# The roots of two late query norms move from ScalarE to VectorE and GpSimd

## Chip, cores and metric

One Trainium2 chip, a program on all 8 cores; each core computes one batch entry, and nothing is exchanged between the cores. The metric is the device time of the slowest core in microseconds.

## What is computed

One mixer layer over 2048 latent tokens and 256 context tokens, D_MODEL 1024. The part that matters here is the query path of the multi-head latent attention:

```python
def _rms_norm(t, g):
    tf = t.astype(jnp.float32)
    y = tf * lax.rsqrt(jnp.mean(jnp.square(tf), axis=-1, keepdims=True) + RMS_EPS)
    return (y * g.astype(jnp.float32)).astype(t.dtype)

def _mla_q(cq, q_norm_g, w_uq):                      # cq: 256 channels per token
    q = _rms_norm(cq, q_norm_g) @ w_uq
    q = q.reshape(cq.shape[:-1] + (MLA_HEADS, QK_NOPE + QK_ROPE))
    return q[..., :QK_NOPE], q[..., QK_NOPE:]

def _mla_attend(qn, qr, kn, kr, v):
    scale = (QK_NOPE + QK_ROPE) ** -0.5
    s = jnp.einsum('bqhd,bkhd->bhqk', qn, kn) + jnp.einsum('bqhd,bkd->bhqk', qr, kr)
    p = jax.nn.softmax(s.astype(jnp.float32) * scale, axis=-1).astype(v.dtype)
    return jnp.einsum('bhqk,bkhd->bqhd', p, v)
```

Beside it run a gated short convolution, two SiLU gates, two output projections, a sigmoid merge, an output projection and a layer norm.

## The kernel before

The program has four stages, each written as one function per engine: modulation and the compressed projections (`..._0`), attention (`..._1`), the remaining input projections with the convolution and the SiLU gates (`..._2`), and the merge, the output projection and the layer norm (`..._3`). Every engine runs its own list in order; semaphores with constant counts tie them together.

**Attention.** The queries are cut in four chunks of 512 tokens and the 8 heads in two groups of four, which gives 8 "quads"; each quad runs over 18 key tiles of 128 keys. So there are NK = 144 key tiles (called tile 0 to 143 here) and two steps per tile (`STEPS`), of two heads each. For tile k TensorE issues, in this order (`tensor_1`): the scores of step 2k+2, one part of a "fill", the scores of step 2k+3, and the sums of tile k (the denominator with a matrix of ones, then two halves of the values). ScalarE takes one exponential of 128x1024 per step (L813). A score group waits for the exponential two steps before, as there are two score buffers. At the end of a quad (tiles 17, 35, 53, 71, ...) VectorE copies the denominator and the two sums out of PSUM (`sums_out`, L1009), and the next quad's sums wait for these copies.

**Fills** (`FILL_ORDER`) are other matmul work put into attention by hand, in units: `cq` (the compressed queries of a chunk, 8 passes in four tiles), `q` (query products, one tile), `sq` (the sum of squares for a query norm, one tile), `k` and `v` (last keys and values), `xc`, `cc`, `bc` (products for the convolution). All fills use a single PSUM bank, `fill_ps`: the next unit waits until the one before has been read (`fill_free`). Nearly every reader is VectorE (`fill_out`), which runs through the tiles in order and at each does, in this order: the output of a unit that ends there, the quad's copies, a square (`SQUARE_AT`), a norm (`NORM_AT`), convolution terms (`CONV_AT`), the reciprocals and products of a finished quad (`ATTEND_AT`, `attend`, L1016 and L1020), and terms of the gate vector (`GATE_AT`, `gate_term`, L989).

**The late query norms.** Chunks 2 and 3 of the queries are normalised during attention. For chunk 2 the unit `sq20` sums the squares at tile 26, for chunk 3 `sq30` at tile 72. In the kernel before, ScalarE reads the bank: after the exponential of step 54 (146) a logarithm with scale 1/256 and the epsilon as bias (L819), after step 55 (147) an exponential with scale -0.5 (L824); the result is the tile `rs_f`. VectorE multiplies the two halves of `cq_f` by it (`late_cq`, L977) at tile 32 (78). The products of chunk 2 are used from unit `q20` at tile 60, those of chunk 3 from `q30` at tile 92; `cq_f` is written again by `cq30` at tile 59. The unit after `sq20` is `xc01` (tile 27), the one after `sq30` is `q24` (tile 73).

At tile 25 VectorE has the gate terms 3 and 4 after the output of `cc00`, at tile 32 terms 5 and 6, at tile 35 the output of `cc01` (followed by a fill at tile 36), the quad's copies and term 7; at tile 73 the reciprocals and products of quad 3, at tile 77 the output of `bc01` (followed by a fill at tile 78).

**GpSimd** casts weight blocks 4 to 14 from float32 to bfloat16 during attention (`w_cast`, L305), in order. Block 6 arrives after the gate terms' rows in the same three staging buffers, which SP fills in order (`stream_dma`, L294); cast 8 waits for the fill of tile 65, cast 10 for that of tile 55, cast 11 for that of tile 125. In the last stage GpSimd raises a 128x1 variance to the power -0.5 (L1246) and adds the layer norm's bias (L1248), while VectorE merges (L1389).

Of the kernel before, what the change touches and what calls it, by code (L numbers as in the profile page):

```python
# [7 lines left out]
AF = mybir.ActivationFunctionType  # L8
ALU = mybir.AluOpType
# [6 lines left out]
RMS_EPS = 1e-6  # L16
# [14 lines left out]
FILLS, FILL_PARTS, FILL_END = [], {}, {}  # L31
# [8 lines left out]
    FILL_END[_k - 1] = len(FILLS)  # L40
    FILLS.append((_what, int(_name[-2]), int(_name[-1])))
FILL_AT = {unit: r for r, unit in enumerate(FILLS)}
FILL_BY_DVE = [sum({"sq": 0, "k": 2}.get(unit[0], 1) for unit in FILLS[:r + 1]) for r in range(len(FILLS))]
SQ_END = {FILLS[r][1]: k for k, r in FILL_END.items() if FILLS[r][0] == "sq"}
LOG_AT = {2 * k + 2: n for n, k in SQ_END.items()}
ROOT_AT = {2 * k + 3: n for n, k in SQ_END.items()}

SQUARE_AT = {3: ("cq", 2, 0), 20: ("cq", 2, 1), 59: ("cq", 3, 0), 65: ("cq", 3, 1)}
NORM_AT = {32: 2, 78: 3}  # L50
CONV_AT = {55: ((0, 0), (0, 1)), 61: ((0, 2),), 117: ((1, 0), (1, 1)), 121: ((1, 2),)}
ATTEND_AT = {21: (0, 0, 4), 40: (1, 0, 4), 55: (2, 0, 1), 61: (2, 1, 4), 73: (3, 0, 4), 93: (4, 0, 4), 113: (5, 0, 4),
             129: (6, 0, 4)}
# [46 lines left out]
def build_program():  # L100
# [23 lines left out]
    sp, act, pool, pe, dve = nc.sync, nc.scalar, nc.gpsimd, nc.tensor, nc.vector  # L124
    sem = nc.alloc_semaphore

    def sb(name, at, shape, dt):

        return nc.alloc_sbuf_tensor_at(name, list(shape), dt, offset=SBUF0 + at)
# [45 lines left out]
    s_fmm = sem("fill_product")  # L175
    s_fe = sem("fill_by_dve")
    s_fsq = sem("late_squares_by_dve")
    s_fln = sem("late_logs_by_act")
    s_frs = sem("late_rstd_by_act")
    s_fcq = sem("late_cqn_by_dve")  # L180
    s_cv = sem("early_conv_by_dve")
    s_u0 = sem("u_ends")
# [23 lines left out]
    def bank(i):  # L206
        return P[i // 2][:, (i % 2) * 512:(i % 2 + 1) * 512]
# [7 lines left out]
    consts = sb("consts", 2 * KB + 128, [128, 8], F32)  # L215
# [16 lines left out]
    def w_by_act(k):  # L232
        return k < 4 or k >= 15
# [24 lines left out]
    def fill_free(r, product=False):  # L258

        if product:  # L260
            return s_fmm, r + 1
        if FILLS[r][0] == "sq":
            return s_fln, FILLS[r][1] - 1
        return s_fe, FILL_BY_DVE[r]

    def w_used_count(k):

        if k < 4:
            return px_count_sem(k) if k < 2 else fill_free(FILL_AT["cq", 3, k - 2], True)
        if k < 10:  # L270
            return s_fmm, FILL_AT[("xc", "cc", "bc")[(k - 4) % 3], (k - 4) // 3, 3] + 1
        return s_d1mm, 4 * (k - 10) + 4
# [23 lines left out]
    def w_cast(k):  # L296
        e = act if w_by_act(k) else pool
        u = STREAM_AT["w", k]
        e.wait_ge(s_wst[u % 3], 16 * (u // 3 + 1))
        if k >= 5:  # L300
            e.wait_ge(*w_used_count(k - 5))
        if w_by_act(k):
            act.copy(out=wbf[k % 5][:], in_=wst[u % 3][:]).then_inc(s_wca, 1)  # L303
        else:
            pool.tensor_copy(out=wbf[k % 5][:], in_=wst[u % 3][:]).then_inc(s_wcp, 1)  # L305
# [21 lines left out]
    def tab_q(n, h):  # L327
        return tabq[n % 2][:, 0:512] if h % 2 else tabq[n % 2][:, 512:1024]

    def tabq_dma(n):  # L330
        if n == 2:
            sp.wait_ge(s_uqe, 8)
        elif n == 3:
            sp.wait_ge(*fill_free(FILL_AT["q", 1, 7]))
        sp.dma_start(out=tabq[n % 2][0:64, 0:512], in_=tabq_d[n]).then_inc(s_tq[n], 16)
        sp.dma_start(out=tabq[n % 2][64:128, 512:1024], in_=tabq_d[n]).then_inc(s_tq[n], 16)
# [446 lines left out]
    rs_f = sb("rs_f", 162 * KB, [128, 512], F32)  # L783
    ones_f = sb("ones_f", 0, [128, 128], F32)
    Sps, num, den_ps, fill_ps = P[0:2], (bank(4), bank(5)), bank(6), bank(7)

    def fill_used(unit):

        return fill_free(FILL_AT[unit])  # L790
# [9 lines left out]
    def gpsimd_1():  # L800
        pool.wait_ge(s_modtp, 1)
        pool.memset(ones_f[:], 1.0).then_inc(s_onesf, 1)
        pool.wait_ge(s_hxd, 12)
        pool.wait_ge(s_hxp, 28)
        pool.memset(u[:, 0:1], 0.0).then_inc(s_u0, 1)
        pool.memset(u[:, NTOK + 1:NTOK + 2], 0.0).then_inc(s_u0, 1)
        for k in range(4, 15):
            w_cast(k)

    def scalar_1():  # L810
        for i, (k, p) in enumerate(STEPS):
            act.wait_ge(s_qk, i + 1)
            act.activation(out=pt[i % 4][:], in_=Sps[(i + 1) % 2][:], func=AF.Exp, scale=SM_SCALE).then_inc(s_exp, 1)  # L813
            if i in LOG_AT:
                n = LOG_AT[i]
                act.wait_ge(s_fmm, FILL_AT["sq", n, 0] + 1)
                if n == 3:
                    act.wait_ge(s_fcq, 2)
                act.activation(out=rs_f[:], in_=fill_ps, func=AF.Ln, bias=consts[:, 0:1],  # L819
                               scale=1.0 / 256.0).then_inc(s_fln, 1)  # L820
            if i in ROOT_AT:
                n = ROOT_AT[i]
                act.wait_ge(s_fln, n - 1)
                act.activation(out=rs_f[:], in_=rs_f[:], func=AF.Exp, scale=-0.5).then_inc(s_frs, 1)  # L824
        for hf in range(2):
            act.wait_ge(s_gmm, 1)
            act.copy(out=gate_bc[:, hf * 512:(hf + 1) * 512], in_=bank(2 + hf)).then_inc(s_gbc, 1)
# [109 lines left out]
    def vector_1():  # L937
        def fill_out(r):
            what, a, b = FILLS[r]
            if what == "sq":  # L940
                return
            dve.wait_ge(s_fmm, r + 1)
            if what == "cq":
                if a == 3:
                    dve.wait_ge(s_fcq, 2)
                dve.tensor_copy(out=cq_f[b][:], in_=fill_ps).then_inc(s_fe, 1)
            elif what == "k":
                k0 = KCH[4][0]
                dve.tensor_copy(out=kT[0:64, 2 * b, k0:k0 + 512], in_=fill_ps[0:64, :]).then_inc(s_fe, 1)
                dve.tensor_copy(out=kT[64:128, 2 * b + 1, k0:k0 + 512], in_=fill_ps[64:128, :]).then_inc(s_fe, 1)  # L950
            elif what == "v":
                dve.tensor_copy(out=vals[:, 14 + b, :], in_=fill_ps).then_inc(s_fe, 1)
            elif what == "q":
                if b == 0:
                    dve.wait_ge(s_tq[a], 32)
                dve.tensor_tensor(out=qT[:, a % 2, b, :], in0=fill_ps, in1=tab_q(a, b), op=ALU.mult).then_inc(s_fe, 1)
            elif what == "xc":
                dve.tensor_copy(out=u[:, 1 + b * 512:1 + (b + 1) * 512], in_=fill_ps).then_inc(s_fe, 1)
            elif what == "cc":
                dve.wait_ge(*fill_used(("xc", a, b)))  # L960
                dve.tensor_tensor(out=u[:, 1 + b * 512:1 + (b + 1) * 512], in0=fill_ps,
                                  in1=u[:, 1 + b * 512:1 + (b + 1) * 512], op=ALU.mult).then_inc(s_fe, 1)
            else:
                dve.wait_ge(s_cv, 3 * a + 3)
                dve.tensor_tensor(out=vcv[a][:, b * 512:(b + 1) * 512], in0=fill_ps, in1=vcv[a][:, b * 512:(b + 1) * 512],
                                  op=ALU.mult).then_inc(s_fe, 1)

        def square(unit):
            b = unit[2]
            dve.wait_ge(*fill_used(unit))  # L970
            dve.tensor_tensor(out=sq_f[b][:], in0=cq_f[b][:], in1=cq_f[b][:], op=ALU.mult).then_inc(s_fsq, 1)

        def late_cq(n):

            dve.wait_ge(s_frs, n - 1)
            for h in range(2):
                dve.tensor_tensor(out=cqn[:, h, n * 512:(n + 1) * 512], in0=cq_f[h][:], in1=rs_f[:],  # L977
                                  op=ALU.mult).then_inc(s_fcq, 1)
# [44 lines left out]
        for k in range(NK):  # L1023
# [5 lines left out]
            if k in SQUARE_AT:  # L1029
                square(SQUARE_AT[k])  # L1030
            if k in NORM_AT:
                late_cq(NORM_AT[k])
            for j, t in CONV_AT.get(k, ()):
# [10 lines left out]
    def join_1(e):  # L1044
        e.wait_ge(s_att, 16)

    sync_1(), gpsimd_1(), scalar_1(), tensor_1(), vector_1()

# [73 lines left out]
    def tensor_2():  # L1123
        for r in range(56):
# [5 lines left out]
            elif r == 3:  # L1130
                pe.wait_ge(s_fe, FILL_BY_DVE[-1])
            elif r in (4, 5):
# [9 lines left out]
    def vector_2():  # L1142
        for j in range(2):
# [17 lines left out]
            for n in range(4):  # L1161
# [3 lines left out]
                                  op=ALU.mult).then_inc(s_d1d, 1)  # L1165
        dve.wait_ge(s_fe, FILL_BY_DVE[-1])
        dve.wait_ge(s_d1d, 22)
# [343 lines left out]
```

## Time and profile before

| | us |
|---|---|
| median of 3 runs | 715.85 |
| lowest and highest | 714.76, 716.79 |
| the profiled execution, its own time | 715.41 |
| its span on the slowest core (core 5) | 714.3 |
| spans of all cores | 710.3 to 714.3 |
| busy: TensorE, ScalarE, VectorE, GpSimd | 664.4, 418.4, 341.8, 151.1 |
| mean granted clock of TensorE, all cores | 0.985 to 0.996 |

The median counts the whole run; the span is from the first to the last instruction of one core, 1.1 us less than the same execution's own time. Attention reaches from about 95 to 387 us of the span; from there to 705 us TensorE works without gaps that show in the chain of waits.

### The profile page before, as it was taken

The page shows a single profiled execution, that of the slowest core. Times are in us where ns is not written, and L with a number is a line of the kernel's source. Part 1 is how long each engine was busy: PE and PEld are TensorE (multiplying, and loading weights), DVE is VectorE, ACT ScalarE, POOL GpSimd, SP SyncE. Part 2 cuts the span into 40 slices and gives each one's busy share as a digit, 9 for nine tenths or more (in the row PEclk, how much of TensorE's full clock was granted, in tenths as well). Part 3 has the DMA queues.
Part 4 walks back from the last instruction along what each step waited for, and adds up shares of the span by engine and source line. Part 5 has one row for each costly group of instructions (what it writes and reads, how often), then busy time and mean ns, then how long its engine had stood idle before and what let it go on. Part 6 is the DMA issues. An engine that isn't in the chain of part 4 may idle for free.

```text
span 714.3 us, 17518 instructions; the slowest of 8 cores (710.3 to 714.3 us)
## 1 busy us (share of the span) xinstructions
PE 664.4 (93%) x6879; PEld 309.2 (43%) x6879; DVE 341.8 (48%) x443; ACT 418.4 (59%) x502; POOL 151.1 (21%) x120
## 2 busy tenths in 40 slices
PE   3558879999999999999999999999999999999994
PEld 0123334545445555555544444444444444444442
DVE  0044534455536422426333656444435755665568
ACT  1037579999999999999997224433221222222125
POOL 1027410000001000000100334417302232233236
PEclk9989999999999999999999999999999999999998
DMA  8999940232111200000201576724601212122123
GB/s 250 331 326 316 258 110 3 61 91 62 32 47 32 90 3 3 3 2 3 84 9 32 177 244 201 253 98 124 175 27 60 88 61 89 61 87 84 65 89 148
DMA packets 21297, 76.40 MB, mean 107 GB/s; under 512 B 2401, under 2 KB 4961, under 8 KB 19042
## 3 DMA queue, kind: packets, MB, share of 16 engines
q1 hardware_dynamic: 21218, 75.28, 33.4%
q8 instruction: 58, 0.95, 0.6%
q14 instruction: 21, 0.17, 0.1%
HBM read 64.52 MB, written 8.39 MB: 102 GB/s over the span
## 4 chain that ended last, share of the span: by engine, by line
PE 84%; DMA 6%; ACT 3%; issue 2%; DVE 2%; SPq 2%; POOL 1%; DVEq 0%; ACTq 0%; POOLq 0%
PE pb L854 16%; PE pb L1307 15%; PE pb L1064 14%; PE pb L872 12%; PE pb L1340 8%; PE pb L1316 8%; DMA xst<-x_t 6%; PE pb L911 5%; ACT pt L813 3%; PE pb L601 2%; PE pb L907 1%; PE pb L904 1%; SPq L382 1%; POOL hxT L462 1%; SPq L294 1%
## 5 line engine op out<-in xcount | busy, mean ns | idle before, releaser
L813 ACT ACTIVATE pt<-pb 128x1024 bf16<-128x1024 f32 x288 | 280.7, 1022 | 7.9 <-PE pb L854 3.9
L854 PE MATMUL pb<-qT,kT 128*32 128x512 bf16 x2304 | 179.8, 379 | 4.4 <-issue 2.0
L1307 PE MATMUL pb<-hxT,wgt 128*128 128x512 bf16 x512 | 115.6, 379 | 0.0
L1064 PE MATMUL pb<-hxT,wbf 128*128 128x512 bf16 x448 | 96.9, 379 | 0.0
L872 PE MATMUL pb<-pt,vals 128*32 128x512 bf16 x1152 | 90.9, 379 | 0.0
L854 PEld LDWEIGHTS pb<-qT,kT 128*32 128x32 bf16 x2304 | 57.0, 94 | 74.0 <-issue 67.4
L1268 ACT ACTIVATE sgc<-pb 128x512 f32<-128x512 f32 x32 | 19.1, 597 | 104.4 <-PE pb L1307 99.8
L1307 PEld LDWEIGHTS pb<-hxT,wgt 128*128 128x128 bf16 x512 | 50.1, 98 | 60.4
L305 POOL CAST wbf<-wst 128x1024 bf16<-128x1024 f32 x11 | 11.6, 1081 | 278.2 <-PE pb L911 145.5
L1064 PEld LDWEIGHTS pb<-hxT,wbf 128*128 128x128 bf16 x448 | 43.8, 98 | 53.0 <-issue 0.4
L911 PE MATMUL pb<-hxT,wbf 128*32 128x512 bf16 x768 | 59.1, 379 | 0.0
L872 PE MATMUL pb<-pt,ones_bf 128*32 128x512 bf16 x576 | 58.8, 379 | 0.0
L1340 PE MATMUL pb<-wo_bf,merged 128*128 128x512 bf16 x256 | 57.2, 379 | 0.0
L1385 DVE TENSOR_TENSOR sgc<-pb,sgc 128x512 f32<-128x512 f32 x32 | 22.1, 691 | 55.2 <-PE pb L1316 52.3
L872 PEld LDWEIGHTS pb<-pt,vals 128*32 128x32 bf16 x1152 | 35.7, 97 | 28.1 <-issue 2.9
L303 ACT CAST wbf<-wst 128x1024 bf16<-128x1024 f32 x13 | 13.6, 1044 | 55.9 <-DMA wst<-w_blk 33.2
L1246 POOL TENSOR_TENSOR mv<-mv,consts 128x1 f32<-128x1 f32 x12 | 17.5, 1456 | 127.3 <-DVE mv L1415 127.3
L1268 ACT ACTIVATE sgl<-pb 128x512 f32<-128x512 f32 x32 | 19.1, 597 | 35.6 <-PE pb L1307 35.6
L1117 ACT ACTIVATE sgm<-pb 128x512 f32<-128x512 f32 x32 | 19.1, 597 | 32.9 <-PE pb L1064 31.7
L1340 PEld LDWEIGHTS pb<-wo_bf,merged 128*128 128x128 bf16 x256 | 25.1, 98 | 30.2
L1248 POOL TENSOR_TENSOR rr<-rr,lnb 128x1024 f32<-128x1024 f32 x12 | 32.8, 2733 | 17.3 <-ACT rr L1256 17.3
L601 PE MATMUL pb<-hxT,wbf 128*128 128x512 bf16 x96 | 25.9, 419 | 9.7 <-DVE ckvn L724 5.8
(141 smaller groups left out, 716.5 us busy)
## 6 DMA issues: line engine op xcount, KB each, us to landing
wst<-w_blk SPq DMA_DIRECT2D x40, 512.0 KB, 5.0
wa<-w_ada SPq DMA_DIRECT2D x8, 1024.0 KB, 17.1
xst<-x_t SPq DMA_DIRECT2D x8, 1024.0 KB, 12.8
out<-rr SPq DMA_DIRECT2D x15, 512.0 KB, 2.7
wst<-x SPq DMA_DIRECT2D x12, 512.0 KB, 3.8
wst<-w_ada SPq DMA_DIRECT2D x8, 512.0 KB, 4.3
wst<-w_o SPq DMA_DIRECT2D x8, 512.0 KB, 4.4
kT<-krot SPq DMA_DIRECT2D x8, 256.0 KB, 6.9
```

Source lines behind the costliest of these rows:

```text
L601: ins = pe.matmul(px_bank(ci, what)[:, :W], lhsT=wbf[what][:, kc * 128:(kc + 1) * 128], rhs=rhs, start=(kc == 0), stop=(kc == 7))
L813: act.activation(out=pt[i % 4][:], in_=Sps[(i + 1) % 2][:], func=AF.Exp, scale=SM_SCALE).then_inc(s_exp, 1)
L854: ins = pe.matmul(Sps[(i + 1) % 2][m:m + 32, j * 512:(j + 1) * 512], lhsT=kT[:, h0 + j, kt * 128 + m:kt * 128 + m + 32], rhs=qT[:, qc % 2, ...
L872: ins = pe.matmul(out[32 * h:32 * h + 32, :], lhsT=lhsT, rhs=pt[(2 * k + h // 2) % 4][:, (h % 2) * 512:(h % 2 + 1) * 512], start=(kt == 0) ...
L911: ins = pe.matmul(fill_ps[m:m + 32, :], lhsT=w[:, c * 128 + m:c * 128 + m + 32], rhs=hxT[:, c, b * 512:(b + 1) * 512], start=(c == 0), sto ...
L1064: ins = pe.matmul(out, lhsT=wbf[k % 5][:, kc * 128:(kc + 1) * 128], rhs=hxT[:, kc, n * 512:(n + 1) * 512], start=(kc == 0), stop=(kc == 7))
L1248: pool.tensor_tensor(out=rr[s][:], in0=rr[s][:], in1=lnb[:], op=ALU.add).then_inc(s_yp, 1)
L1268: act.activation(out=dst[m % 2][:], in_=gbank(m, t), func=AF.Sigmoid).then_inc(s_sig, 1)
L1307: ins = pe.matmul(gbank(m, t), lhsT=wgt[:, 2 * i + t, kc * 128:(kc + 1) * 128], rhs=hxT[:, kc, n * 512:(n + 1) * 512], start=(kc == 0), st ...
L1316: ins = pe.matmul(gbank(m, t), lhsT=wb[:, j, i * 128:(i + 1) * 128], rhs=src[:, j, n * 512:(n + 1) * 512], start=(j == 0), stop=(j == 3))
L1340: ins = pe.matmul(wbank(m, hf), lhsT=merged[n % 2][:, kc, (m % 4) * 128:(m % 4 + 1) * 128], rhs=wo_bf[:, kc, hf * 512:(hf + 1) * 512], sta ...
L1385: dve.tensor_tensor(out=gate[s][:], in0=gbank(m, t), in1=gate[s][:], op=ALU.mult).then_inc(s_mrg, 1)
```

## The change

VectorE reads the sum of squares out of the fill bank, multiplies by 1/256 and adds the epsilon, in the order of its other fill outputs (so at tile 26 and 72). GpSimd then raises `rs_f` in place to the power -0.5, with a constant column broadcast as second operand, between its weight casts: the first root after cast 5, the second after cast 10. The logarithm and the exponential of ScalarE go. The norms (`late_cq`) move from tile 32 to 48 and from tile 78 to 88. `fill_used(("sq", n, 0))` is now the count of VectorE's fill outputs.

```diff
-FILL_BY_DVE = [sum({"sq": 0, "k": 2}.get(unit[0], 1) for unit in FILLS[:r + 1]) for r in range(len(FILLS))]
-SQ_END = {FILLS[r][1]: k for k, r in FILL_END.items() if FILLS[r][0] == "sq"}
-LOG_AT = {2 * k + 2: n for n, k in SQ_END.items()}
-ROOT_AT = {2 * k + 3: n for n, k in SQ_END.items()}
+FILL_BY_DVE = [sum({"k": 2}.get(unit[0], 1) for unit in FILLS[:r + 1]) for r in range(len(FILLS))]
...
-NORM_AT = {32: 2, 78: 3}
+NORM_AT = {48: 2, 88: 3}
...
-        if FILLS[r][0] == "sq":
-            return s_fln, FILLS[r][1] - 1
         return s_fe, FILL_BY_DVE[r]
...
-        for k in range(4, 15):
+        def root(n):
+            pool.wait_ge(*fill_used(("sq", n, 0)))
+            pool.tensor_tensor(out=rs_f[:], in0=rs_f[:], in1=consts[:, 2:3].to_broadcast([128, 512]),
+                               op=ALU.pow).then_inc(s_frs, 1)
+
+        for k in range(4, 6):
+            w_cast(k)
+        root(2)
+        for k in range(6, 11):
+            w_cast(k)
+        root(3)
+        for k in range(11, 15):
             w_cast(k)
...
             act.activation(out=pt[i % 4][:], in_=Sps[(i + 1) % 2][:], func=AF.Exp, scale=SM_SCALE).then_inc(s_exp, 1)
-            if i in LOG_AT:
-                n = LOG_AT[i]
-                act.wait_ge(s_fmm, FILL_AT["sq", n, 0] + 1)
-                if n == 3:
-                    act.wait_ge(s_fcq, 2)
-                act.activation(out=rs_f[:], in_=fill_ps, func=AF.Ln, bias=consts[:, 0:1],
-                               scale=1.0 / 256.0).then_inc(s_fln, 1)
-            if i in ROOT_AT:
-                n = ROOT_AT[i]
-                act.wait_ge(s_fln, n - 1)
-                act.activation(out=rs_f[:], in_=rs_f[:], func=AF.Exp, scale=-0.5).then_inc(s_frs, 1)
...
             what, a, b = FILLS[r]
+            dve.wait_ge(s_fmm, r + 1)
             if what == "sq":
-                return
-            dve.wait_ge(s_fmm, r + 1)
-            if what == "cq":
+                if a == 3:
+                    dve.wait_ge(s_fcq, 2)
+                dve.tensor_scalar(out=rs_f[:], in0=fill_ps, scalar1=1.0 / 256.0, scalar2=RMS_EPS, op0=ALU.mult,
+                                  op1=ALU.add).then_inc(s_fe, 1)
+            elif what == "cq":
```

## Rows read from the trace of the kernel before

**Rows 1.** Windows: stretch, its us, busy us of PE, PEld, DVE, ACT, POOL
```profile
156.00:240.00 84.00, 84.00 (x1548) 42.38 (x1540) 39.31 (x43) 82.87 (x87) 5.55 (x5) 1.00 0.20 59
```
**Rows 2.** Timeline around tile 26: start us, us, engine, line, operation [idle before]
```profile
150.41 2.67 DVE L989 SCALAR_TENSOR_TENSOR gate_bc<-wst,cs,gate_bc 128x1024 f32<-128x1024 f32 x2
...
151.38 0.62 PE L854 MATMUL pb<-qT,kT 128*32 128x512 bf16 x8
...
152.16 0.68 ACT L819 ACTIVATE rs_f<-pb,consts 128x512 f32<-128x512 f32 x1
...
152.73 1.03 ACT L813 ACTIVATE pt<-pb 128x1024 bf16<-128x1024 f32 x1
...
153.09 0.62 PE L911 MATMUL pb<-hxT,wbf 128*32 128x512 bf16 x8
...
153.63 0.64 ACT L824 ACTIVATE rs_f<-rs_f 128x512 f32<-128x512 f32 x1
...
153.90 0.61 PE L854 MATMUL pb<-qT,kT 128*32 128x512 bf16 x8 [0.19 <-ACT pt L813]
...
156.24 0.61 PE L854 MATMUL pb<-qT,kT 128*32 128x512 bf16 x8
```
**Rows 3.** Chain of waits, in order of time, tiles 7 and 8
```profile
112.60 0.71 DVE kT L950
...
113.55 0.42 PE pb L895 x4
```
**Rows 4.** Timeline around tile 72
```profile
242.67 1.28 DVE L1009 COPY att_f<-pb 128x512 f32<-128x512 f32 x2
...
243.06 0.62 PE L854 MATMUL pb<-qT,kT 128*32 128x512 bf16 x8
...
243.71 0.79 PE L872 MATMUL pb<-pt,vals 128*32 128x512 bf16 x8
...
245.58 0.61 PE L854 MATMUL pb<-qT,kT 128*32 128x512 bf16 x8 [0.19 <-ACT pt L813]
...
247.93 0.78 PE L854 MATMUL pb<-qT,kT 128*32 128x512 bf16 x8
```
**Rows 5.** GpSimd's lines (ns min/median/max), then timelines of VectorE and GpSimd
```profile
L470 POOL TENSOR_TENSOR krot<-t,t x4: 1263/1268/1272, 61.3 to 91.1; 64x512 bf16<-64x512 f32 x4
L1246 POOL TENSOR_TENSOR mv<-mv,consts x12: 1453/1456/1467, 542.7 to 694.6; 128x1 f32<-128x1 f32 x12
...
542.46 1.28 DVE L1416 SCALAR_TENSOR_TENSOR rr<-rr,mv,gate_bc 128x1024 f32<-128x1024 f32 x1
542.68 1.47 POOL L1246 TENSOR_TENSOR mv<-mv,consts 128x1 f32<-128x1 f32 x1 [36.80 <-DVE mv L1415]
...
559.39 2.35 POOL L1248 TENSOR_TENSOR rr<-rr,lnb 128x1024 f32<-128x1024 f32 x1 [1.44 <-ACT rr L1256]
559.56 2.73 DVE L1389 TENSOR_TENSOR merged<-sgc,sgl 128x512 bf16<-128x512 f32 x1
```
**Rows 6.** Timelines from tile 32 to the fill of tile 36
```profile
166.12 2.67 DVE L989 SCALAR_TENSOR_TENSOR gate_bc<-wst,cs,gate_bc 128x1024 f32<-128x1024 f32 x2
170.64 0.69 DVE L961 TENSOR_TENSOR u<-pb,u 128x512 f32<-128x512 f32 x1 [1.85 <-PE pb L911]
171.84 0.62 PE L911 MATMUL pb<-hxT,wbf 128*32 128x512 bf16 x8
```
**Rows 7.** Timelines from tile 73 to the fill of tile 78
```profile
249.64 1.29 DVE L1020 TENSOR_TENSOR attT<-att_f,den 128x512 bf16<-128x512 f32 x2 [0.17 <-DVE den L1016]
...
255.59 0.61 PE L907 MATMUL pb<-cqn,wuq_bf 128*32 128x512 bf16 x8
```
**Rows 8.** First stage: TensorE's timeline; windows (the third number from the end is PEclk)
```profile
48.57 3.57 PE L601 MATMUL pb<-hxT,wbf 128*128 128x512 bf16 x8 [5.83 <-DVE ckvn L724]
52.64 1.89 PE L601 MATMUL pb<-hxT,wbf 128*128 128x512 bf16 x8
...
48.00:50.00 2.00, 1.43 (x4) 0.65 (x5) 0.32 (x1) 1.09 (x2) 0.04 (x1) 0.50 1.06 354
```

More of the change, by code:

```diff
@@ L177, in build_program @@
     s_fsq = sem("late_squares_by_dve")
-    s_fln = sem("late_logs_by_act")
-    s_frs = sem("late_rstd_by_act")
+    s_frs = sem("late_rstd_by_pool")
     s_fcq = sem("late_cqn_by_dve")
```

## Prediction

> **What bounds the kernel now.** I read the busy times of a stretch of attention first. In the 84 us shown, TensorE is busy all 84.00 us and ScalarE 82.87 us [rows 1]. TensorE issues 36 matmuls per key tile there (16 scores, 8 of a fill, 12 of the sums), so 1548 of them are 43 tiles and one tile takes 84 / 43 = 1.95 us. A group of 8 takes 8/36 of it, 0.43 us. An exponential followed at once by the next instruction takes 0.90 us of ScalarE (152.73 to 153.63 us in [rows 2]), two of them 1.80, hence about 0.15 us of slack per tile: ScalarE is close behind, but TensorE sets the pace. TensorE's order is fixed and nearly gapless, so what it loses here is not won back, and the stages behind it follow at TensorE's pace: each us saved or lost here is one at the end.
>
> Then I read the timeline where the roots stand. **First place, key tile 26.** The second score groups start at 151.38, 153.90 and 156.24 us [rows 2]: 4.86 us for two tiles of 1.95, so 0.96 us are lost. The logarithm (0.68 us) and the exponential (0.64 us) sit between exponentials of attention, and TensorE waits for the latter. **Second place, tile 72:** starts at 243.06, 245.58 and 247.93 [rows 4], 4.87 us, so 0.97 us over. The sums in between take 0.79 instead of 0.62 us, because a new group of heads waits for VectorE's copies; that 0.17 us is there anyway, so the roots cost 0.80 us.
>
> **What the change removes.** Four ScalarE instructions, 2 x (0.68 + 0.64) = 2.64 us of ScalarE, and with them 0.96 + 0.80 = 1.76 us of the path. Nothing else of ScalarE moves.
>
> **What VectorE gets.** Two tensor_scalar of 128x512 from PSUM, 0.69 us each as the 128x512 PSUM operation of [rows 6]. They now stand in VectorE's queue at the end of tiles 26 and 72, and TensorE's next fill waits for them (the fill bank is single). At the first place VectorE is in the gate terms of tile 25 until 150.41 + 2.67 = 153.08 us [rows 2]. The sum is read until 153.77, and TensorE goes on 0.25 us after VectorE's end, as it does where VectorE ends at 112.60 + 0.71 = 113.31 and TensorE begins at 113.55 us [rows 3]: 154.02. Undisturbed, the fill would start 0.43 us ahead of 151.38 + 1.95, at 152.90. So the new wait costs 1.12 us where the old one cost 0.96: **a loss of 0.16 us**. At the second place VectorE ends the copies at 242.67 + 1.28 = 243.95 [rows 4], the sum at 244.64, TensorE could go on at 244.89, and its slot is 243.06 + 1.95 + 0.17 - 0.43 = 244.75: 0.14 us lost for 0.80, **a gain of 0.66 us**. Both together: 0.50 us gained.
>
> **The norms that move.** late_cq (two operations, 1.28 us) goes from tile 32 to 48 and from 78 to 88. At the new places VectorE has no output due for three tiles (51 and 91), so it hides; its consumers are the query products of tile 60 and of tile 92, and the overwriting of cq_f at tile 59. I cost it at nothing; if the root were late, VectorE would block there, and with it the fills. GpSimd's casts 6 and later stand behind the roots: cast 6 is wanted at tile 68, casts 9 and 10 are waited for only hundreds of us later, and cast 11 waits for tile 125. SP's stream (w6's slot is wanted again only after the query table of tile 47) has the same slack. Nothing for these either as long as the first root takes less than 19 us (the cast before came at 172.8 us), and little beyond.
>
> **How long is the power, T?** No row shows a 128x512 power. From below it is GpSimd's add of two inputs at 512 elements per partition, 1.27 us [rows 5]. From above: the twelve powers of one element per partition take 1.46 us, all alike, but they start in the middle of a VectorE operation with two SBUF inputs (542.46 + 1.28 = 543.74 us) and end 0.41 us after it [rows 5]. Started at once, one would take some 0.14 us more than those 0.41 us, since a held-up VectorE operation of 0.69 us ends 0.55 us after its release (below). So 0.55 us, and if nothing of one element overlaps with the next, 512 x 0.55 = 282 us. The two ends are a factor of 220 apart and no row lies near either, so I take the middle in ratio, the root of 1.27 x 282: **T = 19 us**, an estimate. It is clearly more than an add, because one element alone costs as much as 200 elements of an add, and clearly less than 282 us if the loop overlaps elements at all.
>
 By that rule the power would take some 1.1 us, and the sum would be the 0.50 us gained; the add here agrees with it (1.27 us), the power of one element neither confirms nor excludes it.
>
> **What T costs: VectorE held up.** At 559.39 us GpSimd begins a 2.35 us add, at 559.56 VectorE a tensor_tensor with both inputs in SBUF. That takes 2.73 us instead of 0.69 and ends 0.55 us after GpSimd's end [rows 5]. So such an operation waits for the whole of a GpSimd instruction that reads SBUF; the power reads SBUF and, by the same rows, waits its turn as well. While the first root runs, VectorE meets gate terms 5 and 6 (tile 32), both inputs in SBUF; while the second runs, the two products att_f x den of tile 73. Behind them in VectorE's queue stand fill outputs, for which TensorE waits.
> First: the power starts 0.2 us after the sum, at 153.97. Its end e is followed by the gate terms (2.67 - 0.14 us), the output of cc01 (0.69) and TensorE's start (0.25): e + 3.47. That fill starts at 171.84 before [rows 6], 172.00 with the 0.16 us. Free until e = 168.5, so until T = 14.6 us.
> Second: start 244.64 + 0.16 + 0.2 = 245.0; e + (1.29 - 0.14) + 0.69 + 0.25; the fill behind it starts at 255.59 before [rows 7], 255.09 now. Free until e = 253.0, so until T = 8.0 us.
> Beyond, each us of T costs one us at each place. At T = 18.9: 4.3 + 10.9 = 15.2 us. And after a 5.83 us wait of TensorE its clock is at the lower level (granted 0.50, 1.2 GHz), and 8 matmuls take 3.57 us instead of the 1.89 they take once it has risen [rows 8]: 1.7 us for the second wait, nothing taken for the first.
>
> The Trainium skill (SBUF — State Buffer, "SBUF: two separate sides") has this as an exclusive lock held for the full instruction, whichever starts first. It speaks against this change; the trace shows it for adds (2.73 us instead of 0.69), and for the power only as the one that waits. Without it the two holds would go and the sum would be 715.41 - 0.50.
>
> **Sum:** 715.41 (profiled execution) - 0.50 + 15.2 + 1.7 = 731.8 us. The execution lies 0.44 us under the median of 715.85, so I say 732.
>
> **The rivals.** About 0.3% (2.1 us) is what a measurement of this kernel can tell from no change.
> - *Not slower: the power is short enough, or doesn't hold VectorE up.* Its place is the same two gaps; it decides at T = 10.6 us (8.0, plus 0.5 gained, plus 2.1). Under 8 us the time is 715.85 - 0.5 = 715.3. If the power takes long but doesn't keep the port (it computes more than it reads), it is free until the norms of tiles 48 and 88 wait, at T of about 36 us. For it: the twelve powers of one element end only 0.41 us after their release, start and finish included. Against it: that one element costs as much as 200 of an add. Chance 0.34.
> - *Held up for tens of us, the forecast,* T from 10.6 to 37 us: 718 to 770 us (at 37: 22.4 + 29.0 + 3.4 of clock - 0.5 = 54.3). Chance 0.48.
> - *Elements hardly overlap,* T over 37 us: each us costs two. At T = 110 us it is 95 + 102 + 3.4 - 0.5, so 916 us. For it: the bound of 282. Chance 0.18.
> - *Both sums read for free,* were VectorE idle at both: 1.76 us gained, 714.1, still within 0.3%. At the second place it nearly is; at the first the gate terms stand there on every core that I looked at. Hence hardly any chance of faster: 0.03, part of the first rival.
> - *That the change doesn't do what it says:* the code has no other user of the logarithm in attention, so the ScalarE instructions do go.
>
> **Numbers.** Faster 0.03, within 0.3% 0.31, slower 0.66. The low end, 714.5, leaves out only the freest reading; the high end, 770, is T = 37 and leaves out the third case. The forecast's own range is 718 to 770.
>
> **What would show it.** Right: GpSimd has two powers of about 19 us right behind VectorE's sum; the gate term at tile 32 and the product at tile 73 last as long as the power's remainder; TensorE stands some 4 us ahead of the fill of tile 36 and 11 us ahead of that of tile 78; the exponentials run without the four others between them. The first wait should be 1.1 us ahead of the fill of tile 27. Wrong: powers under 8 us, or gate terms of 1.28 us beside a running power (no hold-up), or both powers over 37 us with VectorE waiting in the norms.

## The result and the profile after

The changed kernel takes 803.43 us, against 715.62 us of the kernel before on the same chip: a ratio of 1.1227 (95% interval 1.1209 to 1.1245), 88 us slower. The forecast was 732, its range ended at 770.

The page's costliest groups, of the changed kernel:

```profile
L803 POOL TENSOR_TENSOR rs_f<-rs_f,consts 128x512 f32<-128x512 f32 x2 | 163.9, 81939 | 71.7 <-DVE rs_f L938 71.7
...
L866 PE MATMUL pb<-pt,ones_bf 128*32 128x512 bf16 x576 | 60.0, 386 | 49.1 <-DVE den L1006 49.1
...
L905 PE MATMUL pb<-hxT,wbf 128*32 128x512 bf16 x768 | 60.0, 384 | 36.2 <-DVE u L955 35.3
...
L974 DVE TENSOR_TENSOR cqn<-cq_f,rs_f 128x512 bf16<-128x512 f32 x4 | 3.3, 873 | 91.9 <-POOL rs_f L803 91.9
```

The first row has the two powers: one of 128x512 takes **81.9 us**, where [rows 5] had an add of 512 columns at 1.27 us. The last row has VectorE's norms (L974), which wait 91.9 us for the two. The rows between show that TensorE stands still twice behind VectorE: 35.3 us ahead of a fill (L905) and 49.1 us ahead of the sums (L866). That is 84.4 us of the 88.

The timelines of GpSimd and VectorE around the first power show where (start, duration, and in brackets the idle time before it and what ended it):

```profile
154.62 81.95 POOL L803 TENSOR_TENSOR rs_f<-rs_f,consts 128x512 f32<-128x512 f32 x1 [60.13 <-DVE rs_f L938]
...
165.79 2.66 DVE L986 SCALAR_TENSOR_TENSOR gate_bc<-wst,cs,gate_bc 128x1024 f32<-128x1024 f32 x2
...
185.52 1.29 DVE L1017 TENSOR_TENSOR attT<-att_f,den 128x512 bf16<-128x512 f32 x2 [0.17 <-DVE den L1013]
...
195.08 0.69 DVE L953 TENSOR_TENSOR qT<-pb,tabq 128x512 bf16<-128x512 f32 x1 [1.25 <-PE pb L901]
236.68 2.04 DVE L974 TENSOR_TENSOR cqn<-cq_f,rs_f 128x512 bf16<-128x512 f32 x2 [40.90 <-POOL rs_f L803]
238.64 0.68 DVE L955 COPY u<-pb 128x512 f32<-128x512 f32 x1
```

The gate terms (L986) and the products (L1017), both with two SBUF inputs, run in the middle of the power and take what they take without it (2.66 us for two, as 2.67 in [rows 6]; 1.29 us as in [rows 7]). Nothing holds them up. After the output of tile 47 (195.08) VectorE enters the norm of tile 48 and stands there until the power ends at 236.57 us. The output of tile 51 (L955) is behind it in VectorE's queue, and TensorE's fill of tile 52 behind that.

At the second place it is the norm of tile 88, and behind it the copies at the end of quad 4 (tile 89), for which the sums of tile 90 wait:

```profile
364.57 1.29 DVE L974 TENSOR_TENSOR cqn<-cq_f,rs_f 128x512 bf16<-128x512 f32 x2 [51.05 <-POOL rs_f L803]
365.78 0.68 DVE L1006 COPY den<-pb 128x512 f32<-128x512 f32 x1
...
366.61 0.62 PE L866 MATMUL pb<-pt,ones_bf 128*32 128x512 bf16 x4 [49.08 <-DVE den L1006]
```

The windows after that wait follow. Each has the start and the length of the stretch first and the granted clock third from the end:

```profile
366.00:368.00 2.00, 1.39 (x12) 0.46 (x15) 1.66 (x3) 0.00 (x0) 0.00 (x0) 0.50 0.00 0
368.00:370.00 2.00, 2.00 (x24) 0.92 (x24) 0.00 (x0) 0.61 (x1) 0.00 (x0) 0.50 0.00 0
370.00:372.00 2.00, 2.00 (x24) 0.80 (x20) 0.69 (x1) 1.32 (x2) 0.00 (x0) 0.50 0.04 8
372.00:374.00 2.00, 2.00 (x40) 0.97 (x32) 0.58 (x1) 1.21 (x3) 0.00 (x0) 0.91 0.00 0
374.00:376.00 2.00, 2.00 (x44) 0.94 (x37) 0.82 (x3) 2.00 (x3) 0.00 (x0) 1.00 0.00 0
```

After 49 us without work TensorE begins at 366.6 us at the lower level (granted 0.50, 1.2 GHz), and issues 24 matmuls in 2 us instead of the 44 from 374 us on. What the two places cost can be taken from the starts of ScalarE's exponentials (median of the eight cores), against the kernel with short powers (e2_short, below). The stretch from step 100 to 142 takes 78.7 instead of 41.3 us, that from 180 to 220 takes 92.7 instead of 40.6 us. These are 37.4 and 52.2 us more, of which 35.3 and 49.1 are the waits and 2.1 and 3.1 what is lost just behind them.

The wait ahead of the fill of tile 27, where the prediction had 1.1 us, looks like this:

```profile
151.20 2.67 DVE L986 SCALAR_TENSOR_TENSOR gate_bc<-wst,cs,gate_bc 128x1024 f32<-128x1024 f32 x2
...
152.17 0.62 PE L848 MATMUL pb<-qT,kT 128*32 128x512 bf16 x8
...
153.79 0.68 DVE L938 TENSOR_SCALAR rs_f<-pb 128x512 f32<-128x512 f32 x1
...
154.73 0.62 PE L905 MATMUL pb<-hxT,wbf 128*32 128x512 bf16 x8 [0.86 <-DVE rs_f L938]
155.16 0.62 PE L848 MATMUL pb<-qT,kT 128*32 128x512 bf16 x8
```

The second score groups are 155.16 - 152.17 = 2.99 us apart instead of 1.94, so 1.05 us are lost.

### The profile page after: what moved, and what is told of

It reads as the page before. It is cut to its first block, busy times and chain, and to the rows that moved or that the text cites. A ratio compares the mean times of both kernels' runs of the same rounds, so it can differ in the third digit from the quotient of the medians.

```text
span 802.9 us, 17518 instructions; the slowest of 8 cores (798.2 to 802.9 us)
## 1 busy us (share of the span) xinstructions
PE 667.8 (83%) x6879; PEld 312.3 (39%) x6879; DVE 344.8 (43%) x445; ACT 417.6 (52%) x498; POOL 313.6 (39%) x122
## 4 chain that ended last, share of the span: by engine, by line
PE 64%; POOL 21%; DMA 5%; ACT 3%; DVE 2%; issue 2%; SPq 2%; DVEq 0%; POOLq 0%; ACTq 0%
POOL rs_f L803 20%; PE pb L1304 14%; PE pb L1061 12%; PE pb L848 10%; PE pb L866 7%; PE pb L1337 7%; PE pb L1313 7%; DMA xst<-x_t 5%; PE pb L905 3%; ACT pt L818 3%; PE pb L595 2%; PE pb L898 1%; PE pb L901 1%; SPq L376 1%; SPq L288 1%
## 5 line engine op out<-in xcount | busy, mean ns | idle before, releaser
L803 POOL TENSOR_TENSOR rs_f<-rs_f,consts 128x512 f32<-128x512 f32 x2 | 163.9, 81939 | 71.7 <-DVE rs_f L938 71.7
L848 PE MATMUL pb<-qT,kT 128*32 128x512 bf16 x2304 | 182.7, 384 | 3.6 <-issue 2.0
L866 PE MATMUL pb<-pt,ones_bf 128*32 128x512 bf16 x576 | 60.0, 386 | 49.1 <-DVE den L1006 49.1
L1061 PE MATMUL pb<-hxT,wbf 128*128 128x512 bf16 x448 | 96.9, 379 | 0.0
L866 PE MATMUL pb<-pt,vals 128*32 128x512 bf16 x1152 | 93.2, 386 | 0.0
L905 PE MATMUL pb<-hxT,wbf 128*32 128x512 bf16 x768 | 60.0, 384 | 36.2 <-DVE u L955 35.3
L848 PEld LDWEIGHTS pb<-qT,kT 128*32 128x32 bf16 x2304 | 58.7, 96 | 72.6 <-issue 64.9
L866 PEld LDWEIGHTS pb<-pt,vals 128*32 128x32 bf16 x1152 | 36.6, 98 | 29.1 <-issue 4.6
L905 PEld LDWEIGHTS pb<-hxT,wbf 128*32 128x32 bf16 x768 | 23.8, 97 | 53.9 <-issue 37.8
L866 PEld LDWEIGHTS pb<-pt,ones_bf 128*32 128x32 bf16 x576 | 18.3, 97 | 66.3 <-issue 53.8
L974 DVE TENSOR_TENSOR cqn<-cq_f,rs_f 128x512 bf16<-128x512 f32 x4 | 3.3, 873 | 91.9 <-POOL rs_f L803 91.9
L456 POOL TENSOR_SCALAR hxT<-xst,mod 128x512 bf16<-128x512 f32 x28 | 22.0, 798 | 51.3 <-DMA xst<-x_t 51.1
```

The source lines that it names most:

```text
L456: pool.tensor_scalar(out=hxT[:, kc, n * 512:(n + 1) * 512], in0=xst[u % 3][:, kc % 4, :], scalar1=scale, scalar2=shift, op0=ALU.mult, op1= ...
L803: pool.tensor_tensor(out=rs_f[:], in0=rs_f[:], in1=consts[:, 2:3].to_broadcast([128, 512]), op=ALU.pow).then_inc(s_frs, 1)
L848: ins = pe.matmul(Sps[(i + 1) % 2][m:m + 32, j * 512:(j + 1) * 512], lhsT=kT[:, h0 + j, kt * 128 + m:kt * 128 + m + 32], rhs=qT[:, qc % 2, ...
L866: ins = pe.matmul(out[32 * h:32 * h + 32, :], lhsT=lhsT, rhs=pt[(2 * k + h // 2) % 4][:, (h % 2) * 512:(h % 2 + 1) * 512], start=(kt == 0) ...
L905: ins = pe.matmul(fill_ps[m:m + 32, :], lhsT=w[:, c * 128 + m:c * 128 + m + 32], rhs=hxT[:, c, b * 512:(b + 1) * 512], start=(c == 0), sto ...
L1061: ins = pe.matmul(out, lhsT=wbf[k % 5][:, kc * 128:(kc + 1) * 128], rhs=hxT[:, kc, n * 512:(n + 1) * 512], start=(kc == 0), stop=(kc == 7))
```

## The experiments

### What does a power cost? e1_widths

Both powers are cut into pieces of different widths, and the last stretch of the second into different numbers of partitions.

```diff
+            if n == 2:
+                cuts = [(0, 128, 0, 4), (0, 128, 4, 36), (0, 128, 36, 164), (0, 128, 164, 512)]
+            else:
+                cuts = [(0, 128, 0, 384), (0, 32, 384, 512), (32, 64, 384, 512), (64, 128, 384, 512)]
+            for p0, p1, c0, c1 in cuts:
...
+                ins = pool.tensor_tensor(out=rs_f[p0:p1, c0:c1], in0=rs_f[p0:p1, c0:c1],
...
```

> The same powers as in the changed kernel, cut in pieces that follow each other: the first root in 4, 32, 128 and 348 columns of all 128 partitions, the second in 384 columns of 128 partitions and then 128 columns of partitions 0 to 31, 32 to 63 and 64 to 127. Theory A (each column costs the same, nothing overlaps, all partitions at once): 0.160 us per column plus some 0.2 us, so 0.8, 5.3, 20.7, 55.9 and 61.6 us, and 20.7 us for each piece however few partitions it has; the last two pieces are added work, so the kernel takes 803 + 41 = 844 us. Rival B (one long instruction has a large cost of its own, or blocks of columns): the pieces of 4 and 32 columns take far more than 0.16 us per column. Rival C (time goes by partitions): a piece of 32 partitions takes a quarter of 20.7 us, or a half for 64.

It took 845.52 us (one run). The chain of waits (start, us) has the pieces one behind the other. Shown are the first root's four and the last two of the second's:

```profile
151.15 1.04 POOL rs_f L813
...
152.32 5.43 POOL rs_f L813
...
157.89 20.74 POOL rs_f L813
...
178.75 55.80 POOL rs_f L813
...
364.56 20.72 POOL rs_f L813
...
385.41 20.72 POOL rs_f L813
```

The piece of 348 columns takes 35.06 us more than that of 128, for 220 columns: **0.159 us per column**, and 0.34 us are left for the instruction. That gives 0.98 and 5.4 us for the small pieces (1.04 and 5.43 measured) and 81.9 us for 512. Rival B falls. 32 partitions of 128 columns take 20.72 us, like 128 partitions, and so do 64: rival C falls. Of what was varied here, only the number of columns counts. Other types or values were not tried.

### Does GpSimd hold VectorE up? e3_adds

In place of the first power GpSimd does eight long adds with two SBUF inputs.

```diff
-            pool.tensor_tensor(out=rs_f[:], in0=rs_f[:], in1=consts[:, 2:3].to_broadcast([128, 512]),
+            if n == 2:
+                for j in range(8):
+                    if j:
+                        pool.wait_ge(s_add, j)
+                    pool.tensor_tensor(out=vcv[0][:], in0=hxT[:, 0, :], in1=hxT[:, 1, :], op=ALU.add).then_inc(s_add, 1)
+                pool.wait_ge(s_add, 8)
+            pool.tensor_tensor(out=rs_f[:, 0:16], in0=rs_f[:, 0:16], in1=consts[:, 2:3].to_broadcast([128, 16]),
```

> In place of the first power GpSimd does eight adds of 128x2048 (two bfloat16 inputs in SBUF, about 4.4 us each by 2.12 ns per element, 35 us in all, into a tile that is free then), and the powers are cut to 16 columns; most of the norm's roots are left out. The prediction's mechanism, taken over whole instructions: gate terms 5 and 6 of tile 32, 1.28 us each without GpSimd, wait for a running add and take up to 5.4 us, and so do term 7 of tile 35 and the products of tile 40. If it is so for adds and not for the power (gate terms beside the 82 us power took 1.28 us), then the power doesn't keep the port while it computes. Rival: VectorE's gate terms never wait for GpSimd in this stretch, whatever it runs: 1.28 us again. Time 715 to 722 us.

It took 715.71 us (one run). The timelines of the same stretch as above:

```profile
152.24 37.34 POOL L808 TENSOR_TENSOR vcv<-hxT 128x2048 f32<-128x2048 bf16 x8 [58.58 <-DVE rs_f L945]
...
163.40 7.47 DVE L993 SCALAR_TENSOR_TENSOR gate_bc<-wst,cs,gate_bc 128x1024 f32<-128x1024 f32 x2
170.79 0.68 DVE L965 TENSOR_TENSOR u<-pb,u 128x512 f32<-128x512 f32 x1
...
184.95 5.18 DVE L1024 TENSOR_TENSOR attT<-att_f,den 128x512 bf16<-128x512 f32 x2 [0.17 <-DVE den L1020]
```

Beside adds, gate terms 5 and 6 take 7.47 us instead of 2.66, the products 5.18 instead of 1.29; the longest single gate term is 4.92 us, as the line's own row has it (ns min/median/max; the adds' row behind it):

```profile
L993 DVE SCALAR_TENSOR_TENSOR gate_bc<-wst,cs,gate_bc x7: 1274/1284/4923, 134.8 to 173.2; 128x1024 f32<-128x1024 f32 x7
L808 POOL TENSOR_TENSOR vcv<-hxT x8: 4073/4726/4886, 152.2 to 185.0; 128x2048 f32<-128x2048 bf16 x8
```

TensorE waits 1.2 us twice for the fill outputs behind them (u L965). The adds are delayed too: the first three, at whose start VectorE runs no operation with two SBUF inputs, take 4.1 us each, and the others, which begin while one is ending, take up to 4.9 us. So the mechanism of the prediction is real for adds and was read rightly from [rows 5]. The power doesn't have it: operations of the same lines, in the same stretch, run beside it at full speed, on all eight cores. Why is open. That it reads little, one column in 0.16 us, is my reading and wasn't tested. The adds also differ from the power in their second input, a full tile where the power has one column broadcast, and no run separates the two.

The Trainium skill (SBUF — State Buffer, "SBUF: two separate sides") has the shared ports locked for the full GpSimd instruction: the adds here agree, the 82 us power does not, and the measurement decides.

### Is it the norms that wait? e4_late and e8_half

e4_late moves the two norms to later tiles and leaves the powers alone; e8_half, further down, cuts both powers to half their columns.

```diff
-NORM_AT = {48: 2, 88: 3}
+NORM_AT = {58: 2, 91: 3}
```

> The changed kernel with the norms at tiles 58 and 91 instead of 48 and 88; the powers are untouched. Theory (VectorE stands in the norm until the 82 us power ends, and the fills and sums behind it wait): the first norm now blocks from the output of tile 59 on and no longer from that of tile 51, so 8 tiles of 1.95 us less, 35.3 to about 19.6 us; the second blocks the fill of tile 92 and no longer the sums of tile 90, 3.2 us less. Together 19 us less: 784 us. Rival (the power itself disturbs the other engines for its whole length, or TensorE waits for something else than the norms): no change, 803 us.

It took 783.66 us, a ratio of 1.0975 (1.0957 to 1.0994). TensorE's waits in attention (us in total, times, longest):

```profile
PE pb L901 <- DVE cqn L974: 45.5, 1, 45.5
PE pb L901 <- DVE cq_f L943: 20.5, 1, 20.5
```

19.6 and 45.9 us were expected. The first is 0.9 us over; its norm, now beside two weight casts, takes 2.9 us where it took 2.0. Moving two numbers, with the powers as they were, took 0.025 off the ratio, 18 us, and the two waits together are 18.4 us shorter; what is left is still these two waits. The rival falls.

```diff
-            pool.tensor_tensor(out=rs_f[:], in0=rs_f[:], in1=consts[:, 2:3].to_broadcast([128, 512]),
+            pool.tensor_tensor(out=rs_f[:, 0:256], in0=rs_f[:, 0:256], in1=consts[:, 2:3].to_broadcast([128, 256]),
```

> The changed kernel with both powers cut to 256 columns: 0.34 + 256 x 0.1594 = 41.1 us each instead of 81.9; half of the norm stays without its root. Theory (only the end of the power against the two norms counts): the first wait was 35.3 us at 81.9 us, so it is free up to 46.6 us and vanishes; the second was 49.1 us, free up to 32.8, and is 8.3 us. With 712.2 us for the kernel with short powers and 2 to 3 us for the lower clock behind the second wait: 723 us. Rival (the cost goes with the power's length as such): 712.2 + half of 91.2 = 758 us.

It took 723.11 us, a ratio of 1.0132 (1.0114 to 1.0151), where the rival had 758 us. The powers' line (ns min/median/max) and TensorE's longest wait:

```profile
L803 POOL TENSOR_TENSOR rs_f<-rs_f,consts x2: 41125/41140/41154, 151.7 to 242.7; 128x256 f32<-128x256 f32 x2
...
PE pb L866 <- DVE den L1006: 8.3, 1, 8.3
```

Half the power doesn't cost half: the first wait is gone, the second is 8.3 us. At the second place a root is free up to 32.8 us and costs one us per us beyond, as both lengths show (41.1 and 81.9 us). The 46.6 us up to which it is free at the first place are worked out from the one wait of 35.3 us in the same way; that 41.1 us are free there agrees.

### The change without the price of the power: e2_short, e5_gates

e2_short cuts both powers to 16 columns, so most of the norm is left without its root.

```diff
-            pool.tensor_tensor(out=rs_f[:], in0=rs_f[:], in1=consts[:, 2:3].to_broadcast([128, 512]),
+            pool.tensor_tensor(out=rs_f[:, 0:16], in0=rs_f[:, 0:16], in1=consts[:, 2:3].to_broadcast([128, 16]),
```

> The changed kernel with both powers cut to 16 columns (about 2.8 us); the other 496 columns of the norm stay without their root. It shows the change without the price of the power. By the prediction's other terms: 0.16 us lost at tile 27, 0.66 us gained at tile 73, so 0.5 us under the kernel before, a ratio of 0.9993. Rival (taking 2.64 us off ScalarE gives them back in full): ratio 0.9963. Rival (the power costs also by its place in GpSimd's queue or through VectorE's sum): over 1.000.

The ratio is 0.9976 (0.9967 to 0.9985), so 1.7 us less than before and not 0.5. It lies between the prediction's 0.9993 and the first rival's 0.9963, and neither is in the interval; the rival over 1.000 falls. Step by step, from the starts of the exponentials (medians of the eight cores): the stretch around tile 27 (steps 50 to 70) takes 20.69 us, before 20.62, so 0.07 us are lost. The stretch around tile 73 (146 to 156) takes 10.05 instead of 10.69 us, and 0.16 us more are won by step 180, so 0.80 us are gained. The prediction had 0.16 and 0.66. Two more gains were not in it: 0.28 us each ahead of the exponentials of steps 208 and 272, treated under e7_small. That makes 1.3 us; the 0.4 us that are left are within the interval.

e5_gates moves gate term 3 as well:

```diff
-GATE_AT = {16: (0,), 17: (1,), 21: (2,), 25: (3, 4), 32: (5, 6), 35: (7,), 39: (8,)}
+GATE_AT = {16: (0,), 17: (1,), 21: (2, 3), 25: (4,), 32: (5, 6), 35: (7,), 39: (8,)}
```

> e2_short with gate term 3 moved from tile 25 to the end of tile 21, so that VectorE is free when the sum of squares of tile 26 is ready. If the wait ahead of the fill of tile 27 comes from the gate terms, it goes from 1.1 us to under 0.2 and the kernel is 1.1 us faster than e2_short, 1.6 us or 0.2% under the kernel before (ratio 0.9978). If it comes from the sum's own reading, nothing changes.

The ratio is 0.9969 (0.9957 to 0.9981). The whole-kernel times don't separate it from e2_short, but the trace does. The fill of tile 27 no longer waits:

```profile
150.97 0.63 PE L905 MATMUL pb<-hxT,wbf 128*32 128x512 bf16 x8
```

Steps 56 to 70 take 13.81 instead of 14.86 us, 1.05 us less, and attention 285.1 instead of 286.6 us. The gate terms were the wait.

### A version that is faster: e6_newton

Here GpSimd's power is gone, and VectorE computes the roots itself, complete, by a first guess and two Newton steps.

```diff
-GATE_AT = {16: (0,), 17: (1,), 21: (2,), 25: (3, 4), 32: (5, 6), 35: (7,), 39: (8,)}
+GATE_AT = {16: (0,), 17: (1,), 21: (2, 3), 25: (4,), 32: (5, 6), 35: (7,), 39: (8,)}
+ROOT_AT = {26: 2, 78: 3}
...
+        def root(n):
+            y, b, x = y_f[:], u[:, 1032:1544], rs_f[:]
...
+            dve.tensor_scalar(out=y_f.bitcast(I32)[:], in0=rs_f.bitcast(I32)[:], scalar1=-0.5, scalar2=1597463007.0,
+                              op0=ALU.mult, op1=ALU.add).then_inc(s_nt, 1)
+            for it in range(2):
...
+                dve.scalar_tensor_tensor(out=b, in0=x, scalar=-0.5, in1=y, op0=ALU.mult, op1=ALU.mult).then_inc(s_nt, 1)
...
+                dve.tensor_tensor(out=b, in0=b, in1=y, op=ALU.mult).then_inc(s_nt, 1)
...
+                dve.scalar_tensor_tensor(out=y, in0=b, scalar=1.5, in1=y, op0=ALU.add, op1=ALU.mult).then_inc(s_nt, 1)
```

> The whole computation without GpSimd's power: VectorE takes the roots itself, from an integer first guess and two Newton steps, seven operations of 128x512 (about 5.6 us) right behind the sum of tile 26 and behind the output of tile 78, and gate term 3 stands at tile 21. If VectorE's idle time hides them (nothing is due from tile 26 to 30 and from tile 78 to 82, 7.8 us each), the time is that of e5_gates, ratio 0.9978 to the kernel before. If its self waits make each operation cost over 1.1 us, the output of tile 30 comes late and TensorE waits up to 1 us: ratio 0.999.

It took 710.98 us, a ratio of **0.9959 (0.9947 to 0.9972)**: 2.9 us faster than the kernel before, and not distinguishable from e5_gates. The expected 0.9978 left out ScalarE's two gaps. The kernel before with only gate term 3 moved was not run. VectorE's timeline behind tile 26:

```profile
150.27 0.68 DVE L935 TENSOR_SCALAR rs_f<-pb 128x512 f32<-128x512 f32 x1
151.06 0.43 DVE L971 TENSOR_SCALAR y_f<-rs_f 128x512 int32<-128x512 int32 x1
151.60 0.69 DVE L975 SCALAR_TENSOR_TENSOR u<-rs_f,y_f 128x512 f32<-128x512 f32 x1
152.40 0.69 DVE L977 TENSOR_TENSOR u<-u,y_f 128x512 f32<-128x512 f32 x1
...
155.58 0.69 DVE L979 SCALAR_TENSOR_TENSOR y_f<-u,y_f 128x512 f32<-128x512 f32 x1
158.03 0.69 DVE L952 COPY u<-pb 128x512 f32<-128x512 f32 x1 [1.76 <-PE pb L902]
```

The steps follow each other every 0.80 us and take 5.2 us in all, and VectorE is idle again 1.76 us before the output of tile 30 is due. What GpSimd needs 82 us for fits into VectorE's gap between two outputs.

### ScalarE's gaps: e7_small

e6_newton gets four tiny activations in the places of the four that the change took out of ScalarE's list.

```diff
+            if i in LOG_AT:
+                n = LOG_AT[i]
+                act.wait_ge(s_fmm, FILL_AT["sq", n, 0] + 1)
...
+                act.activation(out=tiny[:], in_=consts[:, 0:1], func=AF.Ln, bias=consts[:, 0:1],
+                               scale=1.0 / 256.0).then_inc(s_fln, 1)
+            if i in EXP_AT:
+                n = EXP_AT[i]
+                act.wait_ge(s_fln, 2 * (n - 2) + 1)
+                act.activation(out=tiny[:], in_=tiny[:], func=AF.Exp, scale=-0.5).then_inc(s_fln, 1)
```

> e6_newton with four activations of 128x1 back in ScalarE's list, with the waits of the old roots and at the same four places; they compute nothing that is used. In the kernel before, ScalarE stood 0.28 us without a visible reason ahead of the exponentials of steps 208 and 272, in no kernel without its four extra instructions. Theory A (it comes from where ScalarE's instructions lie in its program, as when the next ones are fetched): the two gaps come back, 0.55 us in all. Theory B (it was a consequence of the delays at tiles 27 and 73): they stay away. The four small activations themselves take about 0.2 us each, for which ScalarE has some slack: 0 to 0.8 us more than e6_newton's 711.0 us in either case.

It took 712.20 us, a ratio of 0.9980 (0.9971 to 0.9989). ScalarE's timeline in the second half of attention, of the kernel before:

```profile
306.28 11.88 ACT L813 ACTIVATE pt<-pb 128x1024 bf16<-128x1024 f32 x12 [0.28 <-issue]
...
369.49 10.74 ACT L813 ACTIVATE pt<-pb 128x1024 bf16<-128x1024 f32 x11 [0.28 <-issue]
```

of e7_small:

```profile
302.91 11.88 ACT L820 ACTIVATE pt<-pb 128x1024 bf16<-128x1024 f32 x12 [0.28 <-issue]
314.97 35.07 ACT L820 ACTIVATE pt<-pb 128x1024 bf16<-128x1024 f32 x36 [0.18 <-PE pb L861]
350.22 15.62 ACT L820 ACTIVATE pt<-pb 128x1024 bf16<-128x1024 f32 x16 [0.18 <-PE pb L861]
366.12 14.62 ACT L820 ACTIVATE pt<-pb 128x1024 bf16<-128x1024 f32 x15 [0.28 <-issue]
```

and of e6_newton:

```profile
314.70 35.07 ACT L815 ACTIVATE pt<-pb 128x1024 bf16<-128x1024 f32 x36 [0.18 <-PE pb L845]
349.95 30.25 ACT L815 ACTIVATE pt<-pb 128x1024 bf16<-128x1024 f32 x31 [0.18 <-PE pb L845]
```

"issue" is idle time in which the engine waited for nothing that the profile shows. With four more instructions in ScalarE's list the two gaps of 0.28 us are back, ahead of the same steps 208 and 272 as in the kernel before, on all eight cores. The delays at tiles 27 and 73 are not back: steps 50 to 70 take 19.82 us (19.64 in e6_newton, 20.62 before) and steps 146 to 156 take 10.06 us (10.05 and 10.69). So theory B falls. That it is the fetching of instructions, as theory A says, fits but isn't shown. Shown is that four instructions more far ahead bring the gaps back; their place in the list was not varied. The ratio is 0.0021 above that of e6_newton, 1.5 us, where 0 to 0.8 were expected; the two intervals overlap, and attention is 0.4 us longer.

## Why the prediction was wrong

Three steps failed, and none of them alone gives 803 us. With the power's 82 us and the prediction's other terms it would have said 860 us (715.85 - 0.5 + 141 + 3.4); without the hold-up, but with its own 19 us, 715 us. With both put right, its own threshold for the norms, about 36 us at each place, gives 2 x (82 - 36) + 3.4 - 0.5, so 811 us. That the kernel came out slower, as forecast, was luck as far as the mechanism goes: the hold-up that the forecast added up did not occur.

**The bound and the place of the roots:** right. TensorE sets the pace, and what it loses is not won back.

**The removal and VectorE's sums:** right, with a gain a little too small. 0.50 us were forecast. The trace of e2_short has 0.07 lost at the first place (forecast 0.16) and 0.80 gained at the second (0.66), 0.73 together. 0.56 us of ScalarE's gaps came on top; the sentence that nothing else of ScalarE moves missed them.

**The estimate of T: wrong.** 19 us were taken, the middle in ratio of 1.27 and 282; it is 81.9. The upper end charged the whole 0.55 us of a power of one column to the column. 0.34 us of it is paid once per instruction, by e1_widths; with the 0.2 us that is left for the column, 512 of them give about 100 us and not 282. The lower end, an add, was no power at all. And between such ends the middle in ratio is a choice without a mechanism; by e1_widths a column costs 0.159 us however many stand beside it, so nothing is gained by width. The rule is near for the add here (1.27 us for 512 columns); the power's 0.159 us per column is 74 times what it gives.

**The hold-up of VectorE: wrong for the power.** "Such an operation waits for the whole of a GpSimd instruction that reads SBUF" was carried from adds to the power. e3_adds shows it for adds (4.92 us for a gate term), the changed kernel shows 1.28 us beside the power, one of the signs of being wrong that the prediction had named. The 15.2 us built on it never occurred; at 82 us this step would have given (82 - 14.6) + (82 - 8.0), 141 us, so it was the wrong mechanism and not only a size. That 12 powers ended just behind a VectorE operation spoke for a power that waits for VectorE, not for the reverse.

**The norms, "I cost it at nothing": wrong.** They are nearly the whole cost: 84.4 us of waits and 5.2 us behind them. The sentence behind it, that VectorE would block there if the root were late, named the mechanism; what was missing was its price at T. The threshold of about 36 us in the first rival was near for the second norm (32.8, since the copies at tile 89 block first) and short of the first (46.6). The condition for the casts, under 19 us, was broken as well, at little price: cast 6 ran beside the first norm, which took 2.04 instead of 1.28 us.

**The clock:** 1.7 us were taken for a long wait, from the first stage; 2.1 and 3.1 us are lost behind the two waits here.

**The rivals:** the third case (T over 37 us, chance 0.18) had the size of T right, but priced it by the hold-up at two us per us from 15 and 8 us on. The first (a long power that doesn't keep the port) had the mechanism and the norms right, but counted on a T short enough to be free. What happened is the one's T with the other's mechanism, which no case priced. The range was too narrow because its top stood on a T of 37 us, in the middle of the bounds that the text itself had given.

## What to carry over

Before work goes to an engine "because it has time", ask how long one instruction takes at its full width: an operation seen with one column tells the sum of a fixed part and a column, and both matter. Put the price of being late on the first consumer in an in-order queue, and look for what stands behind that consumer: here 35 and 49 us of TensorE for two norms of VectorE that take 2.0 and 1.3 us. And where an engine with gaps of several us can do the same by a few cheap steps (5.2 us of VectorE for a root), these beat one expensive instruction on the idlest engine.

## What the runs showed of the hardware that was not expected

- GpSimd's power of float32 takes 0.34 us plus 0.159 us per column (e1_widths), and 128 columns take the same 20.7 us for 32, 64 and 128 partitions.
- Adds of 128x2048 on GpSimd stretch VectorE's two-input operations from 1.28 to as much as 4.92 us; a power of 82 us with its second operand broadcast doesn't.
- With four instructions less in ScalarE's list two gaps of 0.28 us went, at two fixed steps far behind, and with four small ones in their places they came back (e7_small), on all cores alike.
